# Compression products between the steps of dense tiles, a later memory sum, and feature-major stick-breaking values

### What does this kernel compute?

```python
h = rms_norm(x, norm1_w)
cols = split_cols(h @ w_in, IN_SIZES)
a_b, a_c, a_u = cols[0:3]                       # 256 columns each
n_q, n_kc, n_vc, n_ks, n_vs, n_kw, n_vw, n_g = cols[3:11]
s_q, s_k, s_v = cols[14:17]                     # 256 columns each

def compress_tokens(kv, cmp_idx, pos, w1, w2):  # w1: 2048 x 256, w2: 256 x 64
    blocks = kv[:, cmp_idx] + pos               # 31 blocks of 32 tokens x 64
    hdn = jax.nn.silu(blocks.reshape(B, 31, -1) @ w1)
    return hdn @ w2
kc = rms_norm(compress_tokens(n_kc, ...)); vc = compress_tokens(n_vc, ...)

# stick-breaking mixer: a from s_q and s_k, then
y_d = jnp.einsum('bhqk,bkhd->bqhd', a, s_v)
# second block
mem_n = rms_norm(mem, norm_mem_kv)
```

### Which lines change?

The four compression blocks go into the steps of the tiles `a_b0`, `a_b1`, `s_q1` and `s_k1`: after each step's three dense matmuls come two compression products. The matmul that sums the squares of memory over the features, `memss`, moves from behind tile `a_u0` to behind tile `a_u1`. The stick-breaking values become two ordinary dense tiles, feature-major, copied raw to SBUF; eight transposes at attention units 2 and 4 and a copy one unit later turn them to token-major.

```diff
-        for t in ("n_q", "a_c", "a_u", "a_b", "s_q", "s_k", "s_v"):
-                split(f"{t}{i}", t, P * i, last="s_v1" if t == "s_v" else None)
+                split(f"{t}{i}", t, P * i)
...
+        STICK_TURN_AT = (2, 4)
+        sv_raw = ar(AV), ar(KCD)
...
-            def compress(kv, half):
+            def features_and_compress(name, kv, half):
...
-                slot_ready(eng, f"cmp{kv}{half}")
                 w = slot(f"cmp{kv}{half}")
-                for m in range(2):
-                    for j in range(8 * half, 8 * half + 8):
-                        last = nc.tensor.matmul(b[:, 32 * m:32 * m + N_CMP],
-                                                w[:, (j % 8) * 256 + m * P:(j % 8) * 256 + (m + 1) * P],
-                                                blk[:, j, :], start=m == 0 and j == 0,
-                                                stop=m == 1 and j == 15)
+                for k in range(KT):
+                    features(name, ks=(k,))
+                    if k == 0:
+                        slot_ready(eng, f"cmp{kv}{half}")
+                    m = k // 4
+                    for jw in (2 * (k % 4), 2 * (k % 4) + 1):
+                        j = 8 * half + jw
+                        last = nc.tensor.matmul(b[:, 32 * m:32 * m + N_CMP], w[:, jw * 256 + m * P:jw * 256 + (m + 1) * P],
+                                                blk[:, j, :], start=m == 0 and j == 0, stop=m == 1 and j == 15)
                 last.then_inc(tile_filled if half else cmp_read, 1)
...
             features("a_u0")
-            b = open_tile(eng, "memss")
-            eng.wait_ge(mem_sum, 1)
-            nc.tensor.matmul(b[:, 0:256], ones, acc[:, 0:256], start=True, stop=True).then_inc(tile_filled, 1)
             turn_query(2)
             norm_sums(eng, "mk1")
             features("a_u1")
             turn_query(3)
-            compress(0, 0)
+            b = open_tile(eng, "memss")
+            eng.wait_ge(mem_sum, 1)
+            nc.tensor.matmul(b[:, 0:256], ones, acc[:, 0:256], start=True, stop=True).then_inc(tile_filled, 1)
             norm_sums(eng, "mk2")
-            features("a_b0")
-            compress(0, 1)
+            features_and_compress("a_b0", 0, 0)
             norm_sums(eng, "mk3")
-            features("a_b1")
+            features_and_compress("a_b1", 0, 1)
             norm_sums(eng, "mq0")
             features("s_q0")
             norm_sums(eng, "mq1")
+            features_and_compress("s_q1", 1, 0)
+            norm_sums(eng, "mq2")
...
-            compress(1, 0)
-            features("s_q1")
-            norm_sums(eng, "mq2")
             features("s_k0")
-            compress(1, 1)
             norm_sums(eng, "mq3")
-            features("s_k1")
+            features_and_compress("s_k1", 1, 1)
             norm_sums(eng, "kc")
+            features("s_v0")
...
-            tokens_wide("s_v0", "s_v0", (0, 1))
-            tokens_wide("s_v1", "s_v0", (2, 3))
+            features("s_v1")
...
             def mem_key_pair(eng, u):
+                if u in STICK_TURN_AT:
+                    i = STICK_TURN_AT.index(u)
+                    turn_tokens(eng, f"svt{i}", f"s_v{i}", sv_raw[i])
...
+            take("s_v0", sv_raw[0])
             take("vc", vc[0:N_CMP], N_CMP, 64)
-            for i in range(2):
-                take(f"s_v{i}", ar(SV + i))
+            take("s_v1", sv_raw[1])
...
             def normalise_memory(eng, u):
+                if u - 1 in STICK_TURN_AT:
+                    i = STICK_TURN_AT.index(u - 1)
+                    b = filled(eng, f"svt{i}")
+                    nc.vector.tensor_copy(sv[:, :, i * P:(i + 1) * P], b[:, :].rearrange("p (t c) -> p t c", c=P))\
+                        .then_inc(taken_dve, 1)
```

More of the change, by code:

```diff
@@ L453, in two_blocks @@
         plan("a_u0", "dve")
+        plan("a_u1", "dve")
         plan("memss", "act")
-        plan("a_u1", "dve")
         plan("a_b0", "dve")
+        plan("a_b1", "dve")
         plan("hid0", "dve", in_bank=6)
-        plan("a_b1", "dve")
         plan("s_q0", "act")
+        plan("s_q1", "act")
         plan("kc", "act")
-        plan("s_q1", "act")
         plan("s_k0", "act")
+        plan("s_k1", "act")
         plan("hid1", "dve", in_bank=6)
-        plan("s_k1", "act")
+        plan("s_v0", "dve")
         plan("vc", "dve")
-        plan("s_v0", "dve", in_bank=2)
         plan("s_v1", "dve", in_bank=3)
+        plan("svt0", "dve", in_bank=2)
+        plan("svt1", "dve", in_bank=4)
         for kv in range(2):
@@ L1817, in turn_tokens @@
                 last.then_inc(tile_filled, 1)
[L1819 to L1835, removed]
             def features_whole(name, load_name, c0, w=S, src=None, big=None):
@@ L2268, in _ @@
             ahead(eng, "a_u0")
+            norm_squares(eng, "mk2")
+            norm_factor(eng, "mk1")
+            ahead(eng, "a_u1")
             take("memss", mem_rb, w=256, func=ACT.Ln, scale=1.0 / D, bias=eps_col)
@@ L2271, in _ @@
             nc.scalar.activation(mem_rb, mem_rb, ACT.Exp, scale=-0.5).then_inc(mem_factor, 1)
-            norm_squares(eng, "mk2")
-            norm_factor(eng, "mk1")
-            ahead(eng, "a_u1")
             norm_squares(eng, "mk3")
@@ L2288, in hidden_exp @@
                                      ACT.Exp, scale=-1.0).then_inc(hid_exp, 1)
+            ahead(eng, "a_b1")
             hidden_exp(0)
-            ahead(eng, "a_b1")
             norm_squares(eng, "mq1")
@@ L2297, in _ @@
             norm_factor(eng, "mq1")
-            take("kc", kc_raw[0:64, 0:N_CMP], 64, N_CMP)
             take("s_q1", ar(SQT + 1), scale=0.125)
@@ L2302, in _ @@
             norm_factor(eng, "mq2")
+            take("kc", kc_raw[0:64, 0:N_CMP], 64, N_CMP)
             taken(eng, "kc")
@@ L2306, in _ @@
             ahead(eng, "s_k0")
-            hidden_exp(1)
             norm_factor(eng, "mq3")
@@ L2310, in _ @@
             ahead(eng, "s_k1")
+            hidden_exp(1)
             norm_factor(eng, "kc")
@@ L2642, in _ @@
             norm_apply(eng, "mk3")
+            conv_gate(1)
             hidden_silu(0)
-            conv_gate(1)
-            for h in range(3):
+            for h in range(4):
                 norm_apply(eng, f"mq{h}")
             hidden_silu(1)
-            norm_apply(eng, "mq3")
             norm_apply(eng, "kc")
+            take("s_v0", sv_raw[0])
             take("vc", vc[0:N_CMP], N_CMP, 64)
-            for i in range(2):
-                take(f"s_v{i}", ar(SV + i))
+            take("s_v1", sv_raw[1])
             eng.wait_ge(mem_factor, 1)
             def normalise_memory(eng, u):
+                if u - 1 in STICK_TURN_AT:
[3 more added lines that the diff above has]
+                        .then_inc(taken_dve, 1)
                 if u >= 4:
```

### What does the profiler show before the change?

One profiled execution on the slowest core, in us unless ns is written; L12 is line 12 of the kernel. 1 busy time (PEld: TensorE's weight loads), 2 busy tenths in 40 slices (PEclk: granted clock), 3 DMA queues, 4 the chain that ended last, 5 costly groups with the idle time before them and its releaser, 6 DMA issues.

```text
span 1920.9 us, 21029 instructions
## 1 busy us (share of the span) xinstructions
PE 1822.8 (95%) x8142; PEld 1387.9 (72%) x8142; DVE 938.4 (49%) x1682; ACT 698.9 (36%) x1264; POOL 209.9 (11%) x171
## 2 busy tenths in 40 slices
PE   4989999998999999998899989998999999999997
PEld 3657756655788888886666668885687888888885
DVE  3343245533545333334444478884445466556333
ACT  4343223454433232233344445553234332223222
POOL 3342100000200000002000033330110200000001
PEclk7998879989999999999999999999999999999998
DMA  6242201013233232232211101111421223232221
GB/s 165 84 125 88 88 1 45 23 66 110 66 120 108 88 101 97 88 109 77 88 45 45 55 23 55 55 56 45 153 88 45 66 95 103 88 103 94 90 86 44
DMA packets 122196, 152.24 MB, mean 79 GB/s; under 512 B 8779, under 2 KB 110561, under 8 KB 121458
## 3 DMA queue, kind: packets, MB, share of 16 engines
q1 hardware_dynamic: 118288, 137.85, 22.6%
q0 software_dynamic: 2112, 10.71, 1.6%
q10 hardware_dynamic: 1698, 2.35, 0.4%
HBM read 144.90 MB, written 6.00 MB: 79 GB/s over the span
## 4 chain that ended last, share of the span: by engine, by line
PE 89%; DVE 3%; ACT 2%; issue 2%; POOL 2%; ACTq 1%; POOLq 0%; DVEq 0%
PE bank L1804 47%; PE bank L1856 14%; PE bank L1182 3%; PE bank L1570 3%; PE bank L1133 2%; PE bank L2057 2%; PE bank L2060 2%; PE bank L1044 2%; PE bank L2162 2%; PE bank L2133 1%; POOL acc L826 1%; PE bank L750 1%; PE bank L1052 1%; PE bank L1946 1%; PE bank L1831 1%
## 5 line engine op out<-in xcount | busy, mean ns | idle before, releaser
L1804 PE MATMUL bank<-act_high,w_high 128*128 128x512 f32 x1344 | 548.9, 408 | 14.2 <-DVE act_low L861 9.4
L1804 PE MATMUL bank<-act_high,w_low 128*128 128x512 f32 x1344 | 528.2, 393 | 0.0
L1804 PE MATMUL bank<-act_low,w_high 128*128 128x512 f32 x1344 | 528.0, 393 | 0.0
L633 ACT ACTIVATE w_high<-ring 128x1024 fp32r<-128x1024 f32 x222 | 234.1, 1056 | 603.6 <-PE bank L1804 407.0
L657 DVE TENSOR_TENSOR w_low<-ring,w_high 128x1024 fp32r<-128x1024 f32 x202 | 254.0, 1259 | 238.5 <-ACT w_high L633 238.5
L1804 PEld LDWEIGHTS bank<-act_high,w_high 128*128 128x128 f32 x1344 | 255.5, 190 | 86.4 <-issue 26.6
L1804 PEld LDWEIGHTS bank<-act_low,w_high 128*128 128x128 f32 x1344 | 256.1, 191 | 53.6 <-issue 5.0
L1804 PEld LDWEIGHTS bank<-act_high,w_low 128*128 128x128 f32 x1344 | 254.9, 190 | 55.1
L1856 PE MATMUL bank<-act_high,w_high 128*128 128x512 f32 x416 | 162.0, 389 | 2.3 <-DVE arena L2924 1.2
L1856 PE MATMUL bank<-act_high,w_low 128*128 128x512 f32 x416 | 161.9, 389 | 0.0
L1856 PE MATMUL bank<-act_low,w_high 128*128 128x512 f32 x416 | 161.8, 389 | 0.0
(11 more groups left out here) (326 smaller groups left out, 2283.4 us busy)
## 6 DMA issues: line engine op xcount, KB each, us to landing
ring<-in_ffn_w SPq DMA_DIRECT2D x32, 1024.0 KB, 5.4
ring<-in_w_in SPq DMA_DIRECT2D x28, 1024.0 KB, 5.3
ring<-in_w_up SPq DMA_DIRECT2D x22, 1024.0 KB, 5.1
ring<-in_w_down SPq DMA_DIRECT2D x11, 1024.0 KB, 4.9
ring<-in_w_mem_kv SPq DMA_DIRECT2D x8, 1024.0 KB, 5.3
ring<-in_cmp_w SPq DMA_DIRECT2D x4, 1024.0 KB, 7.8
ring<-in_w_out SPq DMA_DIRECT2D x4, 1024.0 KB, 5.3
ring<-in_w_mix_out SPq DMA_DIRECT2D x4, 1024.0 KB, 5.2
```

The costliest lines, as they stand in the source:

```text
L633: nc.scalar.activation(part(w_high, name), raw_part(name), ACT.Copy).then_inc(w_rounded, 1)
L1804: last = nc.tensor.matmul(b[0:rows, :], w[:, k, 0:rows], a, start=k == 0 and n == 0, stop=k == KT - 1 and n == 2)
```

### How fast was the old version?

| | before |
|---|---|
| time, median of 3 runs | 1916.95 us |
| profiled execution: time, span | 1922.77 us, 1920.9 us |
| mean granted TensorE clock over the span | 0.962 |
| TensorE busy (matmul) | 1822.8 us, 95% |
| TensorE weight loads | 1387.9 us, 72% |
| VectorE, ScalarE, GpSimd busy | 938.4, 698.9, 209.9 us |
| share of the chain that ended last: TensorE | 89% |

### What was predicted before the run?

TensorE was taken to bound the rewritten stretch, through two long waits and a lowered clock. Terms: 3.2 + 4.0 + 3.3 + 9 - 2.5 = 17 us, giving 1900 us, between 1893 and 1912, with chance 0.88 of faster.

### Faster or slower?

Run time stayed within half a per cent, down by 0.42%.

The changed kernel takes 1911.18 us (median of 7 runs, 1905.57 to 1911.67) against 1917.89 us for the kernel before in the same comparison: ratio 0.9958, 95% interval 0.9941 to 0.9974. A second comparison gave 1907.97 against 1917.2 us, ratio 0.9956 (0.9937 to 0.9975). The gain is about 8 us; 17 us were forecast, and the time lies inside the stated range. The profiled execution took 1911.18 us, its span is 1909.4 us.

What follows compares the result with a forecast made beforehand.

Steps and rivals of the forecast that it cites:

- the clock: 77 us at granted clock 0.84, 12.3 us lost; dense products before compression products were to recover three quarters, 9 us.
- Memory's sum: TensorE's wait for GpSimd's sum over memory: the sum gets a tile's time more, so 3.2 us go.
- Values: Stick-breaking values: the wait for weights goes, 4.0 us with its release; two 5.46 us tiles replace a 14.22 us pass, 3.3 us.
- Transposes: Eight transposes and two VectorE copies at the attention's start, where the clock is already low, add 2 to 3 us.
- The slower outcome: Mixed steps load the clock as little as blocks: four mixed tiles at half clock, about 1933 us; chance of slower 0.06.
- the slack of 1 to 2 us for the first query tile: Weights of later tiles load about as early as before; the first stick-breaking query tile has only 1 to 2 us slack.

### Why the direction was right and the size was not

The gain is 8 us (ratio 0.9958, 0.9941 to 0.9974), and it has two halves. One is the clock: mixed tiles kept full clock where blocks of compression products sometimes lost it. The other is two waits of TensorE and the half clock behind them. With the compression put back into blocks and all else kept, the kernel took 0.9977 and 0.9983 of the time before; with only the dealing kept, 0.9981. So the dealing is worth about 4 us (mean ratio 0.9980 less the changed kernel's 0.9957, times 1917 us), and the two waits and the cheaper value pass together about as much. Projections below means the stretch from the latent mixer's first value product to the attention's first score; the dealing and the value tiles lie in its later part, from the first mixed tile `a_b0` on, which took 64.1 us in both profiles of the changed kernel.

- **The step that failed is the clock.** The prediction read 77 us at a granted clock of 0.84 as 12.3 us lost, and credited the dealing with three quarters, 9 us; about 4 us were measured. The mechanism is real: in seven profiles of kernels with the dealing, the 51.4 us from the first to the last compression product run at clock 1.00. But a block form does not lose the clock each time. Over four profiles of block kernels, 8 of 16 blocks were followed by a tile of 6.7 to 8.2 us, the other 8 by one of 5.5 to 5.7 us: four of four in the profile that the prediction used, then one, two and one. Putting the blocks back made the later part of the projections 4.3 and 2.7 us longer (68.4 and 66.8 against 64.1 us) and the kernel about 4 us slower. And 1.5 us of the 12.3 us lay behind the wait for memory's sum (144 to 148 us, clock 0.62), which no dealing could help. The prediction took one execution of 1922.77 us, where the median was 1916.95 us, for the kernel; another execution of the same kernel went through the projections in 110.2 us and not 114.7 us.
- **Memory's sum, 3.2 us expected: 2.2 to 4.1 us in the projections.** The wait went, and half clock behind it with it, but VectorE's rotation chain, hidden behind it, then held TensorE 0.7 us. With the sum back in its old place the stretch ahead of the first mixed tile took 34.7 us. In the changed kernel's two profiles, whose clock had fallen a little earlier, between 120 and 140 us, it took 32.5 and 32.4 us; with the values turned later, the same code at full clock took 30.6 us. Undone alone it left the time where it was (0.9956).
- **Values, 4.0 + 3.3 us expected: 5.4 us in the later part of the projections.** With token-major values it took 69.5 us against 64.1 us. The wait was 3.5 us of that. The cheaper pass was worth 0.5 us at full clock (two halves of 5.96 us against two tiles of 5.70 us) and not 3.3 us; the other 1.4 us were half clock behind the wait. The prediction booked that half clock, 2.3 us in its profile, as a gain of the form. Undone alone, it too left the time within the intervals; undone together with the sum's move it made the projections 9.0 us longer (105.6 against 96.6 us) and the kernel about 4 us slower.
- **Transposes, 2 to 3 us expected: 1.1 to 1.4 us.** At equal clock (0.91) the attention took 152.5, 152.6 and 152.7 us without them and 153.9 us with them; at 0.90, 154.0 and 155.1 us; at 0.95, 146.3 and 147.5 us. The clock is read to 0.01, and half of that is 0.8 us here, so each pair alone is rough; the three agree. The 5.7 us that the first pair of profiles shows is not theirs: the changed kernel's attention took 158.2 us at clock 0.88 in one execution and 147.5 us at 0.95 in another.
- **The slower outcome** (mixed tiles at half clock, 1933 us) did not come: 9.06 us a tile, 0.1 us over a tile and a block apart. Nor did the slack of 1 to 2 us for the first query tile run out; no wait stands there.

Where did the 18.1 us that the first profiles show in the projections go? About 4.5 us belong to the first profiled execution of before alone (114.7 against 110.2 us). Averaged over two profiles each, the projections are 15.9 us shorter (112.5 to 96.6 us), the attention 0.3 us longer, the stick-breaking stage behind it 0.7 us longer, and what follows the last stick-breaking product 2.0 us longer (1455.1 to 1457.1 us). Those two profiles of before average 1920.6 us and all of its runs about 1917 us, and the changed kernel's two average 1907.5 us, 1 us under the mean of all of its runs (1908.5 us). That brings the profiles' 13 us to about 9 us, next to the 8 us measured. Which of the two waits brings how much of the time is open. The profiles give 2.2 us or more for memory's sum and 4.2 us for the values (5.4 less 1.2 for the transposes), but with either put back alone the times (0.9956 and 0.9952) are no longer than the changed kernel's (0.9958 and 0.9956), and their intervals leave about 3 us.

Each execution has its own places where the clock changes. The Trainium skill, "TensorE: Matmul & The Clock Gate", section "What's actually happening", describes the monitor behind the gate as free-running, not reset by the kernel's start; the traces fit that, with four slow tiles in one execution of the kernel before and one in another, though no run here shows that this is the reason. The same section ties half clock to an idle engine. The waits of 3.2 to 3.6 us here agree with it; the blocks do not, and there the measurement decides. With the blocks put back, TensorE was busy for all 13.6 us of one block, the small products behind it and the tile behind those, which took 7.58 us, and the granted clock of that stretch was 0.75.

### What carries over to other kernels?

Half clock seen in one profile is one draw, not a price: compare the profiled execution with the median, and take a second profile before crediting a change with clock time. Compare only from the point on where two kernels differ: ahead of it the same code took 30.8 us in one kernel's execution and 32.5 us in another's here, which hid 1.7 us of what the blocks cost. Dealing products with few moving columns between dense ones costs next to nothing (0.1 us a tile here), and it kept full clock in all 28 tiles, where only 8 of 16 blocks did; it is worth the mean loss, not the worst. A wait's cost and the half clock behind it should be counted once, and the next wait behind it (here VectorE's 0.7 us) subtracted.

### What did the runs show of the hardware?

- The attention of one unchanged kernel took 147.5 or 158.2 us; 26 us of it held 127 matmuls at granted clock 1.00 in one execution and 82 at 0.55 in the other, with TensorE counted as busy all the time in both.
- Blocks of 32 float32 instructions with 31 moving columns, 3.49 us long at full clock (0.11 us each) with weight loads busy all the time (3.40 of 3.40 us in one of them), were followed by half clock 8 times in 16. In mixed steps of three dense matmuls (0.78 us) and four such instructions (0.36 us) it happened in none of 28 tiles.
- Two waits of TensorE, of 3.2 us and of 3.5 to 3.6 us, were followed by half clock every time, in four profiles each. Where the first was absent, the clock from 140 to 150 us was 1.00 in seven profiles of seven; where the second was absent and the products were dealt out, it was 1.00 up to the attention in five of five. Behind the second wait the half clock cost 1.4 to 2.6 us.
